# The products of weights and activations read their moving operand, and write their bank, from the last column to the first

## The edit

A helper `backward` gives a view of a two-dimensional operand with its columns in falling order. In the three functions that multiply by weights, both the moving operand and the output region of the bank become such views. Column i of the operand still lands in column i of the bank. The stationary operand, the waits, the order of the products and the other matmuls (attention, sums, recurrence, transposes) are as before.

```diff
--- before.py
+++ after.py
@@ -643,6 +643,10 @@
 
         def tensor_program(pe):
             lanes = Lanes()
+
+            def backward(x):
+                return x[:, ::-1]
+
             ada_done = [0]
 
             def gemm_raw(n, key, sums=None):
@@ -670,9 +674,9 @@
                         if sums is not None and k == SUMS_AT[n]:
                             sums(n)
                         pe.wait_ge(s_rl, raw_base(n) + k + 1)
-                        xh, xl = raw_half(n, 0, k)[:, t0:t1], raw_half(n, 1, k)[:, t0:t1]
+                        xh, xl = (backward(raw_half(n, half, k)[:, t0:t1]) for half in range(2))
                         for j, (o, w) in enumerate(g.tiles):
-                            dst = ps[g.banks[j]][0:w, 0:t1 - t0]
+                            dst = backward(ps[g.banks[j]][0:w, 0:t1 - t0])
                             pe.matmul(dst, h[:, c, o:o + w], xh, start=(k == 0), stop=False)
                             pe.matmul(dst, h[:, c, o:o + w], xl, start=False, stop=False)
                             m = pe.matmul(dst, l[:, c, o:o + w], xh, start=False, stop=(k == KD - 1))
@@ -704,11 +708,12 @@
                         if ready is not None:
                             ready(k)
                         end = last and c == nk - 1
+                        xh, xl = (backward(x[:, half, k, g.t0:g.t1]) for half in range(2))
                         for j, (o, w) in enumerate(g.tiles):
-                            dst = ps[g.banks[j]][0:w, 0:n]
-                            pe.matmul(dst, h[:, c, o:o + w], x[:, 0, k, g.t0:g.t1], start=(k == 0), stop=False)
-                            pe.matmul(dst, h[:, c, o:o + w], x[:, 1, k, g.t0:g.t1], start=False, stop=False)
-                            m = pe.matmul(dst, l[:, c, o:o + w], x[:, 0, k, g.t0:g.t1], start=False, stop=end)
+                            dst = backward(ps[g.banks[j]][0:w, 0:n])
+                            pe.matmul(dst, h[:, c, o:o + w], xh, start=(k == 0), stop=False)
+                            pe.matmul(dst, h[:, c, o:o + w], xl, start=False, stop=False)
+                            m = pe.matmul(dst, l[:, c, o:o + w], xh, start=False, stop=end)
                             if c == nk - 1 and j == len(g.tiles) - 1:
                                 m.then_inc(s_slab, 1)
                         if c in ticks(nk):
@@ -731,12 +736,13 @@
                             pe.wait_ge(s_lo, 2 * i + 2)
                         if head == 0 and ready is not None:
                             ready(c)
+                        xh, xl = (backward(x[:, half, c, g.t0:g.t1]) for half in range(2))
                         for j in (2 * head, 2 * head + 1):
                             o, w = g.tiles[j]
-                            dst = ps[g.banks[j]][0:w, 0:g.t1 - g.t0]
-                            pe.matmul(dst, h[:, c, o:o + w], x[:, 0, c, g.t0:g.t1], start=(c == 0), stop=False)
-                            pe.matmul(dst, h[:, c, o:o + w], x[:, 1, c, g.t0:g.t1], start=False, stop=False)
-                            m = pe.matmul(dst, l[:, c, o:o + w], x[:, 0, c, g.t0:g.t1], start=False, stop=(c == nk - 1))
+                            dst = backward(ps[g.banks[j]][0:w, 0:g.t1 - g.t0])
+                            pe.matmul(dst, h[:, c, o:o + w], xh, start=(c == 0), stop=False)
+                            pe.matmul(dst, h[:, c, o:o + w], xl, start=False, stop=False)
+                            m = pe.matmul(dst, l[:, c, o:o + w], xh, start=False, stop=(c == nk - 1))
                         if c == nk - 1:
                             m.then_inc((s_part, s_slab)[head], 1)
                         if head == 1 and c in ticks(nk):
```

## What the kernel has to compute

```python
# first block: L = 272 positions
proj = rmsnorm(h, mix_norm_g) @ w_in                # 2048 x 3904
q, kv = rmsnorm(cq) @ w_q_up, rmsnorm(ckv) @ w_kv_up
h = h + mix @ w_out                                 # after two attentions
g, u = hn @ w_gate, hn @ w_up                       # 2048 x 5632 each
h = h + (silu(conv(g)) * u) @ w_down                # 5632 x 2048
# second block: 256 positions
mod = silu(c) @ w_ada + b_ada
proj = h @ w_in_2                                   # 2048 x 11264
y_a = (a_b * conv(a_c * a_x)) @ w_conv_out
y_b = hgrn2(q, k, v, f) @ w_hgrn_out                # chunked recurrence
x = x + gt_m * (merged @ w_o)
x = x + gt_f * ((silu(h2 @ w_gate) * (h2 @ w_up)) @ w_down)
```

## Where the time went without the edit

| | before |
|---|---|
| runs, us | 2726.7, 2726.81, 2728.16 |
| profiled execution, us | 2724.42 |
| its span, us | 2723.1 |
| mean granted TensorE clock | 0.995 |
| TensorE busy | 2669.0 us, 98%, 22052 matmuls |
| weight loads busy | 2630.2 us, 97% |
| VectorE busy | 1844.6 us, 68% |
| ScalarE busy | 1248.8 us, 46% |
| GpSimd busy | 331.0 us, 12% |
| DMA | 571.22 MB, mean 210 GB/s |

### Profiler output for the unedited kernel

How to read it: one execution, slowest core, us unless ns; L and a number is a source line. 1 busy time by engine, 2 the same in 40 slices (tenths; PEclk the granted TensorE clock), 3 DMA queues, 4 the chain that set the end, 5 groups by cost and what they waited for, 6 DMA issues and landing times.

```text
span 2723.1 us, 51384 instructions
## 1 busy us (share of the span) xinstructions
PE 2669.0 (98%) x22052; PEld 2630.2 (97%) x22052; DVE 1844.6 (68%) x2592; ACT 1248.8 (46%) x1943; POOL 331.0 (12%) x526
## 2 busy tenths in 40 slices
PE   7999999999999999999999999999999999999998
PEld 7888889999999999999999999999999999999998
DVE  6656578777777777787887667766787544444444
ACT  5556655544433444445444443334554443344443
POOL 2110101111111111221000011111211000000001
PEclk9999999999999999999999999999999999999999
DMA  6443445688788878886444578886768656555553
GB/s 202 136 120 91 120 154 171 205 270 270 264 279 275 270 264 272 275 277 202 149 150 151 186 232 274 269 275 212 255 210 268 215 181 190 191 189 189 184 180 122
DMA packets 500084, 571.22 MB, mean 210 GB/s; under 512 B 26704, under 2 KB 473424, under 8 KB 499856
## 3 DMA queue, kind: packets, MB, share of 16 engines
q1 hardware_dynamic: 467968, 463.76, 52.4%
q0 software_dynamic: 31600, 103.80, 11.8%
q10 hardware_dynamic: 288, 0.36, 0.1%
HBM read 565.77 MB, written 2.54 MB: 209 GB/s over the span
## 4 chain that ended last, share of the span: by engine, by line
PE 87%; DVE 7%; ACT 4%; issue 1%; DMA 1%; POOL 0%; SPq 0%; DVEq 0%; ACTq 0%
PE ps L709 27%; PE ps L710 27%; PE ps L711 27%; DVE wl L1816 3%; ACT wh L1306 1%; PE ps L1007 1%; PE ps L838 1%; DMA raw<-in_w_in 1%; DVE nx L1920 1%; DVE lr L2012 1%; PE ps L854 0%; PE ps L811 0%; PE ps L863 0%; PE ps L864 0%; PE ps L676 0%
## 5 line engine op out<-in xcount | busy, mean ns | idle before, releaser
L1816 DVE TENSOR_TENSOR wl<-raw,wh 128x1024 fp32r<-128x1024 f32 (+1 forms) x894 | 1058.8, 1200 | 594.7 <-ACT wh L1306 590.0
L1306 ACT ACTIVATE wh<-raw 128x1024 fp32r<-128x1024 f32 (+1 forms) x894 | 883.0, 1030 | 620.8 <-PE ps L711 604.7
L709 PE MATMUL ps<-xs,wh 128*128 128x256 f32 x2880 | 812.4, 282 | 5.8 <-DVE xs L1897 5.8
L711 PE MATMUL ps<-xs,wl 128*128 128x256 f32 x2880 | 806.8, 280 | 0.0
L710 PE MATMUL ps<-xs,wh 128*128 128x256 f32 x2880 | 805.5, 280 | 0.0
L709 PEld LDWEIGHTS ps<-xs,wh 128*128 128x128 f32 x2880 | 543.8, 189 | 7.6 <-DVE wl L1816 5.8
L710 PEld LDWEIGHTS ps<-xs,wh 128*128 128x128 f32 x2880 | 542.6, 188 | 1.0 <-issue 1.0
L711 PEld LDWEIGHTS ps<-xs,wl 128*128 128x128 f32 x2880 | 540.4, 188 | 0.0
L709 PE MATMUL ps<-xx,wh 128*128 128x258 f32 (+3 forms) x1840 | 530.8, 288 | 3.8 <-DVE xx L1899 3.8
L710 PE MATMUL ps<-xx,wh 128*128 128x258 f32 (+3 forms) x1840 | 522.5, 284 | 0.0
L711 PE MATMUL ps<-xx,wl 128*128 128x258 f32 (+3 forms) x1840 | 521.4, 283 | 0.0
(11 more groups left out here) (378 smaller groups left out, 2758.4 us busy)
## 6 DMA issues: line engine op xcount, KB each, us to landing
raw<-in_w_in SPq DMA_DIRECT2D x118, 1024.0 KB, 5.3
ada_raw<-in_w_ada POOLq DMA_DIRECT2D x384, 256.0 KB, 4.8
raw<-in_w_gate SPq DMA_DIRECT2D x44, 1024.0 KB, 5.8
raw<-in_w_up SPq DMA_DIRECT2D x44, 1024.0 KB, 6.7
raw<-in_w_ffn_gate SPq DMA_DIRECT2D x44, 1024.0 KB, 5.2
raw<-in_w_ffn_up SPq DMA_DIRECT2D x44, 1024.0 KB, 5.3
raw<-in_w_down SPq DMA_DIRECT2D x32, 1024.0 KB, 6.0
raw<-in_w_ffn_down SPq DMA_DIRECT2D x32, 1024.0 KB, 5.4
```

Source lines behind the costliest of these rows:

```text
L709: pe.matmul(dst, h[:, c, o:o + w], x[:, 0, k, g.t0:g.t1], start=(k == 0), stop=False)
L711: m = pe.matmul(dst, l[:, c, o:o + w], x[:, 0, k, g.t0:g.t1], start=False, stop=end)
L1306: act.activation(wh[i % NS][:, part], raw[i % NR][:, part], ACT.Copy).then_inc(s_hi, 1)
L1816: dve.tensor_tensor(wl[i % NS][:, part], raw[i % NR][:, part], wh[i % NS][:, part].bitcast(F32), ALU.subtract).then_inc(s_lo, 1)
```

## Forecast, written ahead of the run

TensorE was taken to bound the kernel from end to end; with no instruction added or removed and 0 ns more for each of an estimated 20,900 products, the time stays 2727 us, range 2697 to 2762.

## On the chip

Slower: a run takes 0.75% more time than it did.

With the change the kernel took 2747.83 us (median of four runs, 2744.47 to 2750.98) against 2727.19 us before: a ratio of 1.0075, 95% interval 1.0058 to 1.0092, so 20.6 us slower.

A forecast was written before the change was run, and what follows sets the result against it.

The forecast's parts named there:

- likeliest case: Whole kernel: time stays within 0.2% of before, 2727 us, chance 0.42.
- all the work touched lies on the path that sets the end: Three product lines hold 81% of the chain of waits; TensorE busy 2669.0 of 2723.1 us, so nothing hides the change.
- one nanosecond a product is worth 20.9 us: Over an estimated 20,900 weight products, 1 ns more each adds 20.9 us, 0.8% of the time.
- a product took 116 ns, of which 9.6 did not stream: Matmuls counted in 20 us windows: 116 ns each, 106.7 for 256 columns alone, so at most some 9.6 ns not streaming.
- turning the bank's order costs nothing: Bank writes: all products on a bank turn together, revisits stay equally far apart, readers come after the last product; 0 ns.
- equal counts of columns mean equal distances, 0 ns a product: Weight products: the same columns are read, multiplied and accumulated, so spacing stays equal, 0 ns a product, 2727 us.
- The rival that the prediction named: Falling operand read costs 1.5 ns a product, at memory borders or meeting weight reads: +31, 2758 us; slower had chance 0.29.
- The half-speed case: Operand read: memory serves falling addresses at half speed, costing over a thousand microseconds; chance 4%.

## Review

### Why the prediction held its range but not its likeliest case

The change reversed the order in which products of weights and activations read the moving operand and write the bank. The forecast was 2727 us, 2697 to 2762, no change likeliest at 0.42, slower at 0.29; measured were 2747.83 us, 0.75% slower. The range held; the likeliest case did not come. That the range held was in part luck: its upper side rested on a guess of 1.5 ns a product that no row had sized.

**The main cause.** The falling read of the moving operand makes the distance between products longer, because how long one product holds up the next depended on where the operand and the weights lie in 256-byte rows relative to each other and on the direction of the read. (Each weight tile has a high and a low half, and three products are made from it: high weights with the high and the low half of the operand, then low weights with the high half. A pair such as high 64, low 0 says how many bytes, modulo 256, the two weight halves begin behind the operand.) Reading backward alone reproduced the whole loss: 2748.08 us. With the weight buffers and one operand moved to another relation of places, the same backward kernel took 2735.48 us and the forward kernel 2733.31, and three products of either large operand took 353.3 ns in both.

**That all the work touched lies on the path that sets the end:** right. TensorE's busy time grew by 27.9 us and the span by 26.5, with the same chain of waits and 0.4 us more idle time ahead of the largest group.

**That one nanosecond a product is worth 20.9 us:** right. There are 20976 products, and the mean distance over the threes that nothing interrupts went from 118.3 to 119.4 ns; 1.15 x 20976 is 24 us, against 20.6 by the medians.

**That a product took 116 ns, of which 9.6 did not stream:** a little low. A count in a 20 us window includes matmuls in flight at its edges. From the starts it was 118.3 ns, all widths together, and 117.4 for the 256 columns of xs (352.1 over three), which need 106.7: some 10.7 ns did not stream.

**That turning the bank's order costs nothing:** right. The backward write alone took 2727.50 us, ratio 0.9998 (0.9988 to 1.0007).

**That equal counts of columns mean equal distances, 0 ns a product:** this is the step that failed. The argument counted columns and put the effect of the order at nothing because no row had a falling read, and what two reads that run at once do to each other stood in it only as a rival. The weights of the next product are loaded while the present one streams (weight loads are busy for 97% of the span), and the distance depends on the places of both: with the largest operand at its one place and the weights in each of their three buffers, three backward products took 353.4, 359.5 or 356.5 ns in the kernel, and forward ones 353.7, 353.7 or 348.7. Nor does the loss need a layout that happens to suit the forward order. The low weights of the kernel always begin 64 bytes before the high ones, which leaves four relations, and an operand that begins at a multiple of 64 bytes meets three of them wherever it begins. By the times of the four (high 64, 128, 192 and 0: forward 353.7, 353.7, 348.7 and 353.3 ns, backward 353.4, 359.5, 356.5 and 356.4) it would lose some 3 to 6 ns on three products at any start; this is an estimate. With TensorE alone and all 16 pairs of places, in one run, backward took 356.5 ns in mean and forward 352.7, but the forward figure is uncertain: at two of the kernel's relations it was 366.1 and 360.0 where the kernel had 353.7. At ten of the 16 pairs the backward order was longer by over 3 ns, at three equal within 0.3, at three shorter; it never had the short cases of 340 to 347 ns, and its shortest was 353.3. So the places set the size of the loss, down to nothing where they were chosen for it, and at most places there is one.

**The rival that the prediction named,** 1.5 ns a product if falling reads meet those of the weights more often, 2758 us, was nearest, with too large a size: it measured 1.15 ns by the starts and 20.6 / 20976 = 0.98 ns by the medians. That the effect lies in how the two reads stand to each other is shown; that they meet more often is not, as nothing in a trace counts such meetings. The half-speed case, to which 4% was given, did not come: the largest losses in the kernel were at high 192, low 128: 2.2% for the largest operand, from 348.7 to 356.5 ns, and 2.5% for the output of the recurrence, from 348.1 to 356.7.

The Trainium skill's page "TensorE: Matmul & The Clock Gate", in its section "Wait — 56ns, not 53.3ns?", gives back-to-back matmuls N / 2.4 GHz plus about 2.5 ns once warm. This case's trace does not agree with that for its products, each with a weight load of its own: 256 columns took 106.7 + 10.7 ns before the change, and 106.7 + 6.6 ns (340.0 over three) at the best places with TensorE alone; the measurement decides. The same page of the Trainium skill, in "Step-by-step: what each phase is for", speaks of two independent read ports, one for the moving operand and one for the weights. By that alone the places of the two could not matter to each other; the runs do not agree. With one weight buffer moved in steps of 32 bytes the forward distance went from 113.5 to 119.9 ns. In the kernel, backward, one and the same pair of weight buffers gave 353.4 ns with the operand 64 bytes before the high weights and 356.3 ns with another operand level with them, so it is not the place of the weights alone: the two reads are not independent in time.

**Still open:** what inside the memory the two reads share, and why a forward read at one pair of places has more than one repeating pattern. The runs show the dependence on places, direction and the period of 256 bytes, not the circuit.

### What to carry to other kernels

When TensorE is busy without a gap, the distance between products is itself a quantity to measure, from start times and not from a mean duration: here some 1 ns a product was 20.6 us. Before a gap of a few microseconds is split into causes, compare the mean granted clocks of the runs too: a clock lower by 0.001 over the whole span is worth an estimated 2.7 us here (0.001 x 2730). Before judging a change of access order or of layout, list the places of the moving operand and of the weights modulo 256 bytes, and compare the two orders at several relations; otherwise the layout is measured, not the change. A backward read of the moving operand was nowhere as short as the best forward ones (353.3 ns over three products against 340.0), so it is not free.

### What the runs showed of the hardware that was not expected

- The distance between products of 256 columns repeats with the place of the weights after 256 bytes, and spans 113.5 to 119.9 ns rising and 117.8 to 120.0 ns falling with one weight buffer, with nothing else at work on the core.
- Pairs of places differ by more than the change: rising triples (three products) took 340.0 ns with the high and the low weights both 64 bytes behind the operand and 366.1 with the high ones at 64 and the low ones at 0.
- A rising read can hold two distances at the same places: at high 64, low 0 the kernel before took 353 to 354 ns for most triples, and 366 to 368 for six in a row between two interruptions.
- The distances run in repeating cycles, as 113, 113, 114 ns at high 64, low 64 rising or 118, 122, 120 ns at high 128, low 64 falling, kept up over 96 products.
- The direction in which a bank is written, and whether it is that of the read, changed the mean triple by no more than 0.2 ns in the four operands compared at each relation (xs, hid, conv and oo).
